# Sixteen more prompt tokens served by fetched expert rows, dense tiles of 432 columns, and the down stage's cast and loads on other engines

**Profiler page.** The page is one execution under the profiler, slowest core; times in us unless marked ns, Lnnn a source line. Parts: engine busy times, 40 slices in busy tenths (PEclk is TensorE's granted clock), DMA queues, the critical chain, the costliest instruction groups (busy, mean ns, idle before and its releaser), DMA issues.

```text
span 2379.5 us, 44338 instructions
## 1 busy us (share of the span) xinstructions
PE 2324.6 (98%) x15016; PEld 2157.3 (91%) x15016; DVE 1745.3 (73%) x3488; ACT 1074.6 (45%) x2063; POOL 949.7 (40%) x535
## 2 busy tenths in 40 slices
PE   7999899999999999999999999999999999999998
PEld 7999679998889999999898999999899999999997
DVE  8975775446647336889886988886688778788877
ACT  6554874466642124333335887886322222222222
POOL 3343465544433433444555444444333332232221
PEclk9999999999999999999999999999999999999998
DMA  3322455433134232334456999998998888888884
GB/s 127 120 79 75 137 184 182 150 106 106 60 121 133 86 119 80 121 116 147 144 163 214 323 335 326 358 346 316 408 330 325 293 303 316 292 307 307 311 292 172
DMA packets 188253, 501.40 MB, mean 211 GB/s; under 512 B 22304, under 2 KB 90944, under 8 KB 184384
## 3 DMA queue, kind: packets, MB, share of 16 engines
q1 hardware_dynamic: 72192, 229.93, 28.7%
q10 hardware_dynamic: 79072, 135.69, 15.9%
q0 software_dynamic: 36864, 134.23, 15.8%
HBM read 424.01 MB, written 76.95 MB: 211 GB/s over the span
## 4 chain that ended last, share of the span: by engine, by line
PE 76%; issue 13%; POOL 5%; DMA 2%; ACT 2%; DVE 1%; POOLq 0%; ACTq 0%; SPq 0%; DVEq 0%
PE ps L1404 25%; PE ps L811 19%; PE ps L1276 16%; POOL wlo L679 4%; PE ps L992 4%; PE ps L1362 4%; PE ps L1031 3%; DMA raw<-wt 1%; PE ps L975 1%; PE ps L1169 1%; PE ps L1138 1%; PE ps L1121 1%; DMA activations<-tmp 1%; ACT whi L1497 1%; PE ps L827 1%
## 5 line engine op out<-in xcount | busy, mean ns | idle before, releaser
L1497 ACT ACTIVATE whi<-raw 128x1024 fp32r<-128x1024 f32 x373 | 394.1, 1058 | 938.9 <-PE ps L1404 470.3
L679 POOL TENSOR_TENSOR wlo<-raw,whi 128x1024 fp32r<-128x1024 f32 x179 | 452.7, 2530 | 621.5 <-ACT whi L1497 621.5
L1276 PE MATMUL ps<-h_hi,whi 128*128 128x448 f32 x1008 | 374.8, 372 | 3.7 <-POOL wlo L679 1.6
L1276 PE MATMUL ps<-h_hi,wlo 128*128 128x448 f32 x1008 | 368.7, 366 | 0.0
L1276 PE MATMUL ps<-h_lo,whi 128*128 128x448 f32 x1008 | 368.6, 366 | 0.0
L1404 PE MATMUL ps<-act_hi,whi 128*128 128x448 f32 x1000 | 368.0, 368 | 0.3 <-DVE act_lo L2117 0.3
L1404 PE MATMUL ps<-act_lo,whi 128*128 128x448 f32 x1000 | 367.9, 368 | 0.0
L1404 PE MATMUL ps<-act_hi,wlo 128*128 128x448 f32 x1000 | 367.9, 368 | 0.0
L690 POOL DMA_INDIRECT row<-pv,row_idx x128 | 180.0, 1406 | 458.8 <-DVE row_acc L2839 440.2
L2809 DVE TENSOR_TENSOR wlo<-raw,whi 128x1024 fp32r<-128x1024 f32 x194 | 237.9, 1226 | 140.3 <-ACT whi L1497 130.5
L690 POOL DMA_INDIRECT row<-pu,row_idx x128 | 187.5, 1465 | 231.4 <-DVE row L2800 213.0
(11 more groups left out here) (393 smaller groups left out, 4668.4 us busy)
## 6 DMA issues: line engine op xcount, KB each, us to landing
raw<-wt SPq DMA_DIRECT2D x245, 512.0 KB, 3.6
raw<-pv SPq DMA_DIRECT2D x128, 512.0 KB, 5.9
activations<-tmp ACTq DMA_DIRECT2D x128, 224.0 KB
gates_dense<-g_block ACTq DMA_DIRECT2D x28, 1024.0 KB, 7.1
g_tiles<-gates_dense ACTq DMA_DIRECT2D x32, 896.0 KB, 6.4
gelu<-activations ACTq DMA_DIRECT2D x128, 224.0 KB, 6.2
a_cum_rows<-decay_sums SPq DMA_DIRECT2D x32, 256.0 KB, 3.2
state_s<-s_in SPq DMA_DIRECT2D x16, 512.0 KB, 7.4
```

The costliest lines, as they stand in the source:

```text
L679: pool.tensor_tensor(lo, raw[n.par][:, :], hi.bitcast(F32), ALU.subtract).then_inc(split_ready, 1)
L1276: mm = pe.matmul(PS[2 * p.par][:, 0:DT], w[slot][:, k, :], x[:, k, 0:DT], start=k == 0 and w is whi and x is HH, stop=k == KD - 1 and w is ...
L1497: act.activation(whi[slot][:, :, :].rearrange("p k c -> p (k c)"), raw[n.par if n.b < N_V else slot][:, :], ACT.Copy)\
```

**Old kernel.**

- median of 3 runs: 2369.48 us (2365.77 to 2373.03)
- the profiled execution: 2381.29 us
- its span: 2379.5 us
- granted TensorE clock, mean: 0.997
- busy: TensorE / VectorE / ScalarE / GpSimd: 98% / 73% / 45% / 40%
- moved by DMA: 501.40 MB, mean 211 GB/s
- chain that ended last: TensorE 76%, issue 13%, GpSimd 5%, DMA 2%, ScalarE 2%, VectorE 1%

**Task.**

```python
def peer_ffn(h, w_q, sub_keys, u_tab, v_tab):
    ...
    s = jnp.einsum('thjd,jnd->thjn', q, sub_keys.astype(f32))
    sv, si = lax.top_k(s, PEER_TOPK)
    comb = (sv[:, :, 0, :, None] + sv[:, :, 1, None, :]).reshape(t, PEER_HEADS, PEER_TOPK * PEER_TOPK)
    cand = (si[:, :, 0, :, None] * PEER_N_KEYS + si[:, :, 1, None, :]).reshape(...)
    best, pick = lax.top_k(comb, PEER_TOPK)
    experts = jnp.take_along_axis(cand, pick, axis=-1)
    gates = jax.nn.softmax(best, axis=-1)
    ...
    def expert_block(args):
        hb, eb, gb = args
        act = jax.nn.gelu(jnp.einsum('td,thkd->thk', hb, u_tab[eb]).astype(f32), approximate=False)
        return jnp.einsum('thk,thkd->td', (gb * act).astype(hb.dtype), v_tab[eb])

y_prompt = rms_norm(x_prompt + ... + peer_ffn(...), norm_final_w)
y_sample = rms_norm(x_sample + ... + peer_ffn(...), norm_final_w)
```

**Patch.** The dense part takes 432 tokens instead of 448. The 16 tokens between have 16 x 128 = 2048 picks, which are laid over the 128 partitions as 16 more fetches of U rows and 16 more of V rows (partition p serves token p mod 16, an eighth of its picks), and a matmul with a 0/1 matrix adds the eight partial sums of each token into the last 16 columns. The fetches of both kinds for these tokens run in the down stage, whose 128 tiles now hold 160 row steps with a ring of five buffers, five steps to four tiles. The gate table is built in 27 turns and nine blocks of 48 tokens instead of 28 turns and seven blocks of 64. In the down stage ScalarE writes the activations' high part, and the loads of activations and gates are issued by SyncE. VectorE's loop over the gate turns and its first down tiles are written out. Routing and the final norm keep their widths.

```diff
-TB = 64
+TB = 48
...
-DT = 448
+DN = 448
+NB = 16
+LANES = P // NB
+DT = DN - NB
...
-BLOCK_U = 8
+BLOCK_U = 2 * BTURNS
...
-RING_V = 4
+RING_V = 5
...
+TURN_ROWS = [4 - (t % 4 == 3 and t < 24) for t in range(TURNS)]
+ROWS_G = sum(TURN_ROWS)
+B_DOTS = P // LANES
+B_ADDS = 25
+STEPS = B_DOTS + ROWS_N
...
@ SyncE, the down stage
+                for m in range(2):
+                    for j in range(4):
+                        n = Idx(N_V + 4 * m + j, i, 8)
+                        sp.wait_ge(split_ready, n.v - 3)
+                        load_v(n, i * 8 + (4 * m + j))
+                        sp.wait_ge(act_ready, i * 8 + (4 * m + j - 3))
+                        if j == 0:
+                            load_gates(m, i * 8 + 4 * m)
+                        load_act(j, i * 8 + (4 * m + j))
...
@ GpSimd
-                    table, s, b = pv, g - ROWS, (g - ROWS) % RING_V
-                    pool.wait_ge(row_used, ROWS if s < RING_V else g + 1 - RING_V)
+                    q = g - ROWS
+                    (table, s), b = ((pu, ROWS + q) if q < B_DOTS else (pv, slot_at(q))), q % RING_V
+                    pool.wait_ge(row_used, ROWS if q < RING_V else g + 1 - RING_V)
...
+            pool.dma_start(parts_dram[:, :, :, :].rearrange("t c l s -> t c (l s)"),
+                           EIJ[DT - (CHUNKS - 1) * P:DN - (CHUNKS - 1) * P, :, :]).then_inc(b_moved, 16)
...
+                    for l in range(LANES):
+                        pool.dma_start(EIB[l * NB:(l + 1) * NB, :, :], parts_dram[:, :, l, :]).then_inc(b_moved, 16)
...
@ TensorE
+            pe.wait_ge(picks_ready, 2)
+            for k in range(KD):
+                mm = pe.transpose(PS[6 + k // 4][:, k % 4 * P:(k % 4 + 1) * P], HB[:, k, :], ident)
             mm.then_inc(rows_turned, 1)
...
+                mm = pe.matmul(PS[d][:, DT:DN], ACCB[:, d * P:(d + 1) * P], pick_b, start=True, stop=True)
                 mm.then_inc(sums_ready, 1)
...
@ ScalarE
-            with act.Fori(0, ET // 8 - 1) as i:
-                        act.wait_ge(act_ready, i * 8 + (4 + 4 * m + j + 1))
-                        if j == 0:
-                            load_gates(m, i * 8 + (8 + 4 * m))
-                        load_act(j, i * 8 + (8 + 4 * m + j))
-                        high(Idx(N_V + 8 + 4 * m + j, i, 8), lag=4)
+            def act_hi(j, v):
+
+                act.wait_ge(act_gated, v + 1)
+                act.activation(ACH[j][:, :], GE[j][:, :], ACT.Copy).then_inc(act_own, 1)
...
+            def ahead(i, m, j):
+
+                high(Idx(N_V + 8 + 4 * m + j, i, 8), lag=4)
+                act_hi(j, i * 8 + (8 + 4 * m + j))
...
@ VectorE
+                if t == 5:
+                    dve.wait_ge(b_moved, 16 * (LANES + 1))
+                    own.mark(dve.tensor_tensor(
+                        HB[:, :, :].rearrange("p k (l t) -> p k l t", l=LANES),
+                        HH[:, :, DT:DN].bitcast(F32).unsqueeze(2).to_broadcast([P, KD, LANES, NB]),
+                        HL[:, :, DT:DN].bitcast(F32).unsqueeze(2).to_broadcast([P, KD, LANES, NB]), ALU.add))
...
-            def acts(b, k, n, first=False):
+            def gated(b, k, n):
 
                 dve.wait_ge(gated_in[b], n.quart * 32 + 32 if b == 0 else n.quart * 16 + 16)
                 ge = GE[b][:, :].rearrange("p (b t) -> p b t", b=BLOCKS)
-                own.link(dve.tensor_tensor(ge, ge, G4[k][:, :, b * TB:(b + 1) * TB], ALU.mult))
-                if not first:
-                    dve.wait_ge(tile_done, n.v - 3)
-                split(ACH[b][:, :], ACL[b][:, :], GE[b][:, :]).then_inc(act_ready, 1)
+                dve.tensor_tensor(ge, ge, G4[k][:, :, b * TB:(b + 1) * TB], ALU.mult).then_inc(act_gated, 1)
+
+            def act_low(b, n):
+
+                dve.wait_ge(act_own, n.v + (ACT_HOTS + 1 - N_V))
+                dve.tensor_tensor(ACL[b][:, :], GE[b][:, :], ACH[b][:, :].bitcast(F32), ALU.subtract)\
+                    .then_inc(act_ready, 1)
...
+            with dve.Fori(5, ET // 8) as i:
                 for m in range(2):
                     for j in range(4):
                         n = Idx(N_V + 4 * m + j, i, 8)
+                        gated(j, m, n)
                         low(n)
-                        acts(j, m, n)
-                        row_add(i * 8 + (4 * m + j - 4), j, i * 2 + (m - 1))
-                own.leave(ET // 8 - 1)
-            for j in range(4):
-                row_add(ROWS - 4 + j, j, ROWS // RING_V - 1)
+                        act_low(j, n)
+                        for x in range(j, j + 1 + j // 3):
+                            x = 5 * m + x
+                            row_step(i * 10 + (x - 5), x, i)
+            down_steps(STEPS - 5, 5)
```

More of the change, by code:

```diff
@@ L400, in build @@
         ACCS = put(over(r3), "row_acc", [P, D])
+        HSB = nc.alloc_sbuf_tensor_at("h_rows_b", [P, D], F32, offset=r3[2] + 4 * D)
+        ACCB = nc.alloc_sbuf_tensor_at("row_acc_b", [P, D], F32, offset=r3[2] + 4 * D)
         OJ = [put(g_r, f"onehot_j{i}", [P, 4, P]) for i in range(QUADS)]
         AI = [put(g_r, f"onehot_i{i}", [P, 4, P]) for i in range(QUADS)]
-        fin_at = g_r[0]
         HS = put(g_r, "h_rows", [P, D])
-        GR = [put(g_r, f"row{i}", [P, D]) for i in range(RING_V)]
-        GR += [nc.alloc_sbuf_tensor_at(f"row{i}", [P, D], F32, offset=sk_at + 4096 * (i - RING_V))
-               for i in range(RING_V, RING)]
+        GR = [put(g_r, f"row{i}", [P, D]) for i in range(4)]
+        GR += [nc.alloc_sbuf_tensor_at(f"row{i}", [P, D], F32, offset=sk_at + 4096 * (i - 4))
+               for i in range(4, RING)]
         gb_r = [over(r1)[0], r2[1]]
         GB = [put(gb_r, f"g_block{i}", [P, P, TB]) for i in range(2)]
-        EJT = put(gb_r, "expert_turned", [P, 4, SEQ])
+        EJT = nc.alloc_sbuf_tensor_at("expert_turned", [P, 4, SEQ], F32, offset=r2[2] + 28672)
+        HB = nc.alloc_sbuf_tensor_at("h_b", [P, KD, P], F32, offset=r2[2] + 20480)
+        EIB = nc.alloc_sbuf_tensor_at("expert_parts_b", [P, 3, P // LANES], F32, offset=r2[2] + 28672 - 256)
         e_r = [over(r1)[0], r2[1]]
@@ L655, in _, with load_next @@
                 load_v(Idx(N_V + j), j)
-            with sp.Fori(1, ET // 4) as i:
-                for j in range(4):
[L658 to L661, removed]
+            for k in range(2):
+                sp.wait_ge(act_out[k], 16 * (ET // 2))
+            def load_next(i, k, j):
+                n = Idx(N_V + j, i, 4)
+                sp.wait_ge(split_ready, n.v - 3)
+                load_v(n, i * 4 + j)
+                sp.wait_ge(act_ready, i * 4 + (j - 3))
+                if j == 0:
+                    load_gates(k, i * 4)
+                load_act(j, i * 4 + j)
+            for j in range(4):
+                load_next(1, 1, j)
+            with sp.Fori(1, ET // 8) as i:
+                for m in range(2):
+                    for j in range(4):
+                        n = Idx(N_V + 4 * m + j, i, 8)
+                        sp.wait_ge(split_ready, n.v - 3)
+                        load_v(n, i * 8 + (4 * m + j))
+                        sp.wait_ge(act_ready, i * 8 + (4 * m + j - 3))
+                        if j == 0:
+                            load_gates(m, i * 8 + 4 * m)
+                        load_act(j, i * 8 + (4 * m + j))
+            sp.wait_ge(rows_done, 3)
             sp.dma_start(y_rows, YR[:, :]).then_inc(stored, 16)
@@ L780, in _ @@
                     rows(k // 2)
+            pool.wait_ge(parts_ready, CHUNKS)
+            pool.dma_start(parts_dram[:, :, :, :].rearrange("t c l s -> t c (l s)"),
+                           EIJ[DT - (CHUNKS - 1) * P:DN - (CHUNKS - 1) * P, :, :]).then_inc(b_moved, 16)
             for t in range(TURNS):
-                for x in range(4 - t % 4 // 3):
-                    rows(RING + t // 4 * ROWS_B + t % 4 * 4 + x)
+                for x in range(TURN_ROWS[t]):
+                    rows(RING + sum(TURN_ROWS[:t]) + x)
+                if t == 0:
+                    pool.wait_ge(b_moved, 16)
+                    for l in range(LANES):
+                        pool.dma_start(EIB[l * NB:(l + 1) * NB, :, :], parts_dram[:, :, l, :]).then_inc(b_moved, 16)
             for k in range(2):
                 low(Idx(N_LU + k))
-            for g in range(RING + ROWS_G, 2 * ROWS):
+            pool.wait_ge(picks_ready, 2)
+            for g in range(RING + ROWS_G, ROWS + STEPS):
                 rows(g)
@@ L1374, in gate_turn @@
                 single(plus(n, 1))
-            for t in range(4):
+            for t in range(BTURNS):
                 gate_turn(t, Idx(N_GU + 2 * t), first=t == 0)
             with pe.Fori(0, BLOCKS // 2) as i:
-                for t in range(8):
-                    gate_turn(i * 8 + (4 + t), Idx(N_GU + BLOCK_U + 2 * t, i, 2 * BLOCK_U))
+                for t in range(2 * BTURNS):
+                    gate_turn(i * (2 * BTURNS) + (BTURNS + t), Idx(N_GU + BLOCK_U + 2 * t, i, 2 * BLOCK_U))
             for k in range(2):
@@ L1990, in g_block @@
```

(82 more changed lines are left out.)

152 lines of the change are left out of this document (83 added, 69 removed).

**Estimate beforehand.** The prediction took TensorE as the bound, busy through the up, gate and down windows. From 2369.5 us it took 43 for narrower matmuls and 3 for a gate turn, added 4 for additions and 4 for DMA: 2331 us, range 2319 to 2349.

**Effect.** The edit saved 1.4% of the run time.

The changed kernel takes 2338.79 us, the median of 4 runs (2337.36 to 2342.3), where the kernel before took 2369.34 us (2365.77 to 2373.03). The ratio is 0.9855 with a 95% interval of 0.9829 to 0.9881. The gain by the medians is 30.6 us. The profiled execution took 2338.71 us, its span is 2336.9 us.

What follows compares the result with a forecast made beforehand.

Steps and rivals of the forecast that it cites:

- One gate turn less: In the gate table's building, one turn of 28 goes, estimated to save 3 us.
- The additions: On TensorE, 8 transposes, 8 matmuls of 16 columns and a final VectorE row step of 1.3 us: together 4 us.
- four tiles in flight: In the down stage, VectorE still has room and four tiles in flight hide its handovers with ScalarE; no cost was given.
- 4 us given back: Allowance for DMA: a few waits at 338 GB/s in down tiles, and shorter gate turns at a share of 0.94 already.
- The forecast's way to a slower kernel: Down-stage DMA stays at 302 GB/s, a tile takes 5.37 us, 128 tiles cost 54 us more: about 2402 us; slower 0.04.
- 26 us saved elsewhere: In the slower case, the saving outside the down stage, set against 54 us more there and 4 us of additions.

Runs made afterwards that it cites:

- the engines' half alone: The kernel before, with ScalarE writing the activations' high part and SyncE issuing activation and gate loads in the down stage: 2386.36 us, ratio 1.0053.

**Why the prediction was right in its sum, and where its terms were off.**

The forecast was 2331 us, with a range of 2319 to 2349, and a gain as all but sure. The measured 2338.8 us lie in the range, with 31 us gained where 38 were forecast.

**The main cause: 16 columns fewer in 6,144 matmuls.** The narrower matmuls are the whole gain; the rest of the change and its side effects cost. The forecast took 7 ns a matmul from the shapes of 448 and 288 columns, 43 us. In the profiles half a gate turn, with 24 such matmuls, went from 6.653 to 6.487 us, 6.9 ns each, and in the down stage the starts went from 202.7 ns (the changed kernel with its matmuls widened to 448 again) to 195.1 ns, 7.6 ns each; over 3,072 each that is 45 us. About a fifth of the 448-column up tiles run at 207 ns and not at 203, which makes it 47. Against the profile of the kernel before, the down stage's step is 11.6 ns, as its 448-column matmuls started 206.7 ns apart in that execution; this step is not taken for the change's. A down tile takes 4.68 us now, where 4.8 were forecast.

The direct test: with only the width put back the kernel took 2377.5 us instead of 2338.8, a loss of 39 us, or 37 without three of its ten runs that are about 12 us longer than the rest. The width is worth more than that, because the narrow kernel alone pays for three things that the wide one hides: a stop of ScalarE (5 us, below), a granted clock of 0.50 behind the handover to the down stage (1.5 us), and longer waits for the low part of the up tiles (3 us). With them the test comes to 46 to 48 us.

These waits the forecast had at nothing. In the up tiles ahead of the gate turns TensorE waited 4.3 us for GpSimd's low part instead of 1.6, and 3.2 us in the three other kernels with 432 columns; with all small waits the loss there is 3 to 4.5 us. As I read it, a narrower tile leaves GpSimd less time than it needs there; no run tests this alone.

The Trainium skill says in "TensorE: Matmul & The Clock Gate", section "Step-by-step: what each phase is for", that throughput is N cycles for N columns, one a cycle; by that rule, an estimate, 16 columns at 2.4 GHz are 6.7 ns. The half gate turn's 6.9 ns nearly agree, and the down stage's 7.6 are 0.9 more.

**One gate turn less: 3 us.** A turn takes 13.3 us in the kernel before, of which two up tiles of 4.9 us are only moved behind the gate turns; 3.5 us are gained. The forecast's estimate of 3 us, for which it gave no working, fits.

**The additions: 4 us, too small.** The eight transposes take 0.9 us, and the eight matmuls that sum the 16 tokens' parts put 0.22 us each between the dense ones, 1.8 us: 2.7 us together, as forecast. The end was under-sized: the forecast had one more row step of 1.3 us there, but with the 16 tokens' fetches, dot products and multiply-adds left out the kernel took 2334.0 us, 4.7 less, of which its trace has 4.0 at the end. With five row steps to four tiles VectorE begins the last of them, and after it the adds of the dense sums, later against TensorE's last tiles. After (VectorE: start, length, idle before), the last row step ends 8.8 us behind the start of the last three tiles at 2302.8; before, 6.4 us:

```profile
2304.04 3.93 DVE L2924 SCALAR_TENSOR_TENSOR row_acc<-row,row_dot,row_acc 128x1024 f32<-128x1024 f32 x3 [0.28 <-DVE row_acc L2924]
2308.16 1.28 DVE L2924 SCALAR_TENSOR_TENSOR row_acc<-row,row_dot,row_acc 128x1024 f32<-128x1024 f32 x1 [0.19 <-DMA row<-pv,row_idx]
2310.31 1.28 DVE L2924 SCALAR_TENSOR_TENSOR row_acc<-row,row_dot,row_acc 128x1024 f32<-128x1024 f32 x1 [0.86 <-DMA row<-pv,row_idx]
```

**The handover to the down stage: not foreseen, 3.8 us.** The forecast said that four tiles in flight hide the handovers between VectorE and ScalarE. In the middle of the stage they do; at its start there is nothing in flight. ScalarE must take up the last up tile, which TensorE has just finished, before it comes to the first cast, and TensorE stands. The chain of waits of the changed kernel from 1712 us (start, length, what):

```profile
1711.84 0.61 PE ps L1339 x3
1712.46 0.02 issue
1712.48 1.06 ACT whi L1565
1713.54 0.43 ACT tmp L1980
...
1714.37 0.31 ACT row_gelu L2103
1714.68 0.46 ACT act_hi L2085
...
1715.16 0.62 DVE act_lo L2937
...
1715.92 1.21 PE ps L1470 x5
```

Behind it TensorE's granted clock is 0.50 for 3.4 us: ten matmuls start 0.35 us apart and not 0.195, which costs 1.5 us more. The same 3.9 us appeared when the kernel before was given this half of the change alone (the cast by ScalarE, the loads by SyncE), and went when the half was undone in the changed kernel. No gain of its own is shown for that half. Given alone it cost 5 us: the runs of both kernels lie in two groups, 11 to 12 us apart, and the medians are 2375.1 us against 2370.4 in the lower and 2386.8 against 2381.2 in the upper. Undone in the changed kernel it gave 2342.1 us against 2338.8, where the intervals overlap. It does relieve VectorE, from 184 us of 200 to 164.

**DMA: 4 us given back, wrong in kind.** DMA went up to 0.97 of its time and 348 GB/s in the down stage, and TensorE's pace did not suffer: without the extra rows, at 317 GB/s, the stage took no less. The forecast's way to a slower kernel, DMA staying at 302 GB/s, is refuted by the same row; its sum had 26 us saved elsewhere where its own terms give 24.5.

What came instead was ScalarE, at the backward branch of its loop over the gate blocks. The loop runs three times. At each of the two branches that are taken ScalarE stands still from the branch to the next instruction, 3.8 us at 1399.5 us and 4.2 us at 1480.9 us (the next instruction is at 1485.0); at the third, which leaves the loop, the next instruction follows after 0.08 us. ScalarE copies the gates out of PSUM and builds half of the one-hots, so TensorE waited too: 0.4 us of delay behind the first stop and 5.3 us behind the second. ScalarE's wait from 1395 to 1410 us and from 1474 to 1494 us in the changed kernel (the profile puts the first down to TensorE, but the branch lies in it):

```profile
ACT g_block L2063 <- PE ps L1425: 4.6, 1, 4.6
ACT g_block L2063 <- issue: 5.0, 1, 5.0
```

The windows of the second stop, of the waits behind it, and of the 3.4 us after them (busy time of TensorE, its weight loads, VectorE, ScalarE and GpSimd, then the granted clock, the DMA share and GB/s):

```profile
1480.80:1485.10 4.30, 4.30 (x28) 4.18 (x27) 3.66 (x9) 0.00 (x0) 1.15 (x1) 1.00 0.93 300
1485.10:1492.00 6.90, 3.93 (x25) 3.15 (x24) 1.35 (x2) 5.80 (x13) 0.00 (x0) 1.00 0.47 188
1492.00:1495.40 3.40, 3.40 (x10) 3.17 (x11) 3.40 (x8) 3.05 (x9) 1.80 (x2) 0.50 0.69 219
1717.30:1720.70 3.40, 3.40 (x12) 3.09 (x11) 3.40 (x7) 2.08 (x4) 0.00 (x0) 0.50 0.44 169
```

ScalarE's column is zero in the first, TensorE is busy for 3.9 of 6.9 us in the second, and in the third its granted clock is 0.50, that is 1.2 GHz and not 2.4; the fourth shows the same after the handover's stall. With the loop written out the kernel took 2333.6 us, 5.2 less, and its gate turns 338.2 us instead of 343.9. The kernel before has one such stop (3.8 us at 1448 us), and the kernel with the width put back has two (3.4 and 4.2 us), and in both no half gate turn around them is longer than 6.65 us. With 448 columns the stops were hidden, with 432 the second is not.

The Trainium skill says in "Runtime: NRT & Kernel Launch", section "Instruction fetch mechanics", that a taken branch out of the window of pages held must fetch its target by DMA first. The traces agree: the branch that is not taken costs 0.08 us, and in each stop lies a packet of 8 KB on a DMA queue that the profile calls "instruction". From 1481 to 1485 us the changed kernel has one, at 1483.5 us, 1.5 us before ScalarE goes on:

```profile
q14 instruction: 1, 0.01, 0.5%
```

The queue's packets do not name the engine that they are for, so the fetch is likely and not proved.

The account, in us: width -47, waits for the low part in the up tiles +3, the stop that the width exposed +5.2, gate turn -3.5, handover +3.8 and the slow clock behind it +1.5, rows at the end +4.0, transposes and sums +2.7. That is -30.3; measured is -30.6. Its terms come from different runs, each with a scatter of 2 us or so, so the agreement is closer than it deserves. The forecast's sum was near in part by luck: it left out the handover, the waits in the up stage and the stop, and the 4 us that it gave back for DMA stood in for some of them.

**What to carry to other kernels.**

Where TensorE is busy all through, cut the streamed columns: the price per column held to a tenth of the forecast, and even 10% more bytes beside it cost nothing in the steady part at 0.97 of DMA's time. Look for the losses at the ends of stages and not in their middle: who must finish the old stage before it can begin the new one, and what is queued behind the last tile. Narrowing TensorE's work can also expose what was hidden beside it, here a stop of ScalarE and GpSimd's low part. Write out a loop with a long body on an engine that others wait for. And compare profiles with the timed runs before taking a difference between two traces for a gain: here 11 of 42 us did not show in the timed gain, and the slower rhythm of one profiled execution accounts for them by its size.

**What the runs showed of the hardware.**

- The same matmuls (128x448, three to a bank of PSUM) ran through the down stage, but for its first tiles, in one of two rhythms, 206.7 or 202.7 ns from start to start, 12 us apart in the end, at a granted clock of 1.00 in both. Three profiles have the first, one the second. Both rhythms also stand side by side in the up stage of all four, changing between tiles. At 432 columns all four profiles have 195.1 ns.
- The shorter matmuls left TensorE's weight loads, 188 ns each, with 192.6 us of 200 busy, and still set no floor: the 288-column matmuls start 0.13 us apart with as many loads.
- In the seven profiles that have ScalarE's loop over the gate blocks, each of the eleven taken backward branches stopped ScalarE for 3.4 to 4.8 us, with 389 instructions to an iteration in the changed kernel's trace; the seven branches that left the loop took 0.08 us. In two shorter loops of ScalarE in the changed kernel, 71 instructions to an iteration ahead of the gate turns and 42 in the down stage, the next instruction follows a branch after about 0.16 us. No run shows where between 71 and 389 the stop begins. With the loop written out there was no stop.
- After 3.0 us of waits in 6.9 us, and after the one wait of 3.8 us ahead of the first down tile, TensorE's granted clock in the changed kernel was 0.50 for 3.4 us. In the kernel with the width put back the same wait of 3.8 us brought no fall, and in the kernel before with the engines' half alone one of 3.9 us brought 6.8 us at 0.50.
